# A two-block model on eight cores: order of weight loads at the ends of parts, an earlier split of the keys' tile, moved filler and idle matmuls

## The chip, the cores and the metric

The kernel runs on the 8 cores of one Trainium2 chip, without communication: every core computes 64 of 512 tokens, and for these recomputes what it needs of the earlier ones. The metric is the device time of the slowest core in microseconds. Engines are named TensorE (PE), VectorE (DVE), ScalarE (ACT), GpSimd (POOL) and SyncE (SP), which issues nearly all loads.

## The reference

x is 512 tokens of 1024 channels, float32. What is computed is a chain of residual layers:

```
x = x + gated_deltanet(rms_norm(x)) @ w_out        # 8 heads, dk 128, dv 256, chunked delta rule
k, v = shared_kv(x)                                # 4 heads of 64, window of 128 tokens
x = x + sliding_window_attention(rms_norm(x))      # 32 query heads, bias by distance, sink
x = x + 0.5 * swiglu_ffn(rmsnorm(x))               # part 0, inner width 2816
x = x + pool_mixer(rmsnorm(x))
x = x + 0.5 * swiglu_ffn(rmsnorm(x))               # part 1
x = x + 0.5 * swiglu_ffn(rmsnorm(x))               # part 2
x = x + conformer_conv(rmsnorm(x))                 # pointwise, 31 taps, layer norm, pointwise
x = x + 0.5 * swiglu_ffn(rmsnorm(x))               # part 3
out = rmsnorm(x)
```

## The kernel before

Every float32 product with a weight is made of three: weights and activations are each split in a high part (rounded by ScalarE to fp32r) and a low part (what is left, subtracted by VectorE), and TensorE adds high x high, low x high and high x low. So each weight tile goes through a load by SP, a rounding on ScalarE, a subtraction on VectorE and the products on TensorE. Every engine runs its instructions in the order written; semaphores tie them together.

**First layer (delta rule).** 32 weight tiles of 1 MiB, named by `TILES`, go through a ring of `W_RING` = 5 buffers `w_raw`; tile t lies in buffer `raw_slot(t)` (L101), and the next load into a buffer waits until the products of its last tile are done. "I" tiles are input projections, "F" tiles the output projection of the head pair before ("fed"), "O" tiles (the last two) that of the last pair. The 8 heads go in 4 pairs. `pe_a(i)` writes pair i's own small products in order (squares, key by key `kk`, query by key, transposes, the levels A4/X4, A5/X5, A6/X6 of a triangular inverse, then per chunk v_new, outputs and states), and between them `fill(n)` puts n steps of the next projections, three products each; these go to banks 0 and 1 of PSUM, which ScalarE frees by `take(c)`. `act_a` holds ScalarE's order (`take`, `rounded(k)` for tile k of the pair, copies), `dve_a` VectorE's (`split(k)`, `by_rows` for the inverse, the state). At the end of the last pair `pe_tile` (L580) multiplies the two O tiles: 16 products of two matmuls over four banks, each added to x by `add_chunks` on VectorE (L590).

**Seam.** The buffers of the second half lie over those of the first: `in_raw` over the normalized input, `in_hi` (two buffers) over slots 0 to 3 of the `w_raw` ring, so rounding of input tile 0, the keys' and values' weights, waits in `high_in` until the O tiles' products are done. `pe_keys` transposes x and multiplies tile 0 for two token blocks; `act_keys` and `dve_keys` first round and subtract tile 0 by halves, then split x.

**Second half.** Input tiles (`in`, 57 of 2 MiB, as four transfers of 512 KB) go through a ring of `IN_RAW` = 3 buffers, output tiles (`out`, 57 of 1 MiB) through `OUT_RAW` = 4. Input tile 0 is that of the keys, 1 to 8 of the attention, 9 to 19 of part 0, 20 to 30 of part 1, 31 to 41 of part 2, 42 to 45 of the first pointwise product, 46 to 56 of part 3; output tiles 0 to 7 attention, 8 to 18 part 0, 19 the pool, 20 to 30, 31 to 41, 42 to 45 and 46 to 56 as above. In each part step s multiplies input tile s and, three steps later, output tile s (`OUT_LAG` = 3), so three output tiles and their products remain at the end of a part (its "tail", here counted from the last product of its last input tile to the last of its last output tile). SP's queue has one order for all, made by `load_order` (L283): the tiles are sorted by the place in TensorE's order at which their buffer comes free, then by their own place:

```
order = sorted(use, key=lambda u: (place.get((u[0], u[1] - ring[u[0]]), -1), place[u]))
```

SP waits before each for that buffer; output tiles 1 to 3 also wait for both products of the keys' tile, as `hk_hi` and `hk_lo` lie there. At the end of part 0 that gives ... in 19, out 16, in 20, out 17, in 21, out 18, in 22, out 19. In the attention `pe_b` (L2351) overlaps four stages of eight groups of four heads over steps j = 0 to 10; `act_b` rounds the halves of input tile j + 3 in step j, between the copies and exponentials. `pe_warm` issues idle 128-column matmuls into a bank that nobody reads.

## Time and profile before

| | before |
|---|---|
| median of 3 runs (lowest, highest) | 1200.26 us (1199.3, 1200.75) |
| profiled execution, its own time | 1210.91 us |
| its span, slowest core (6) | 1208.9 us (cores 1175.5 to 1208.9) |
| busy PE, DVE, ACT of the span | 90%, 68%, 56% |
| subtraction of one half of an input tile (L1995 DVE) | 114 times, mean 2288 ns |
| rounding of one half (L1989 ACT) | 114 times, mean 1919 ns |
| chain that ended last | PE 59%, DVE 11%, issue 11%, DMA 8%, ACT 5%, SP's queue 5% |
| busy share of the transfer engines within parts 0, 1 and 2 (slices 22 to 24, 27 to 32 of 40) | 8 or 9 tenths and more |
| bytes loaded | 226.86 MB, mean 188 GB/s |

The page comes from one execution, on the slowest of its cores. "Busy" is the share of the span; a busy TensorE is not one at its peak. The chain that ended last is followed back from the last instruction, at each step to what released it. In rows of the trace, the first numbers are the start (us from the span's start) and the length; `ps` is PSUM, `SPq` the queue of SP. In an answer by windows the numbers are the length of the window, the busy time and the number of instructions of PE, PE's weight loads, DVE, ACT and POOL, then PE's granted clock (1.00 is 2.4 GHz, 0.50 is 1.2 GHz), the busy share of the transfer engines and GB/s.

### The profile page before, as it was taken

What the parts mean: (1) busy time and instruction counts of PE and PEld (TensorE: products, weight loads), DVE (VectorE), ACT (ScalarE), POOL (GpSimd) and SP (SyncE); (2) the same over time, 40 slices, a digit from 0 to 9 for tenths busy, and PEclk for the clock granted to TensorE, in tenths of its full rate; (3) what the DMA queues carried; (4) which work ended last, traced back from release to release, by engine and by line L of the source; (5) the groups of instructions that cost most, each with busy time, mean ns of one, the idle gap of its engine ahead of it and who ended that gap; (6) DMA issues with size and microseconds to landing.
All of it is one profiled execution on the core that took longest, in us unless ns stands there. A gap on an engine that the chain in (4) does not pass through costs nothing.

```text
span 1208.9 us, 17068 instructions; the slowest of 8 cores (1175.5 to 1208.9 us)
## 1 busy us (share of the span) xinstructions
PE 1085.7 (90%) x6725; PEld 904.7 (75%) x6725; DVE 819.8 (68%) x1325; ACT 676.2 (56%) x978; POOL 44.4 (4%) x101
## 2 busy tenths in 40 slices
PE   7989989899989878969988998899969977999996
PEld 6768879788878767747877886778757865798885
DVE  4769567446845643759864875588749865885976
ACT  4664274237324602747763764387549865783764
POOL 4000000000000000101001000000000000000000
PEclk9989998788889989989998998899979998999999
DMA  8324142323313350499844999679989996805993
GB/s 223 102 73 140 37 104 75 100 71 105 102 39 105 123 159 1 120 285 257 283 173 124 317 312 317 227 223 316 316 293 292 314 300 243 276 1 197 312 323 125
DMA packets 128914, 226.86 MB, mean 188 GB/s; under 512 B 7393, under 2 KB 68299, under 8 KB 128835
## 3 DMA queue, kind: packets, MB, share of 16 engines
q1 hardware_dynamic: 125423, 214.69, 55.9%
q0 software_dynamic: 2880, 9.93, 3.6%
q10 hardware_dynamic: 532, 1.15, 0.3%
q8 instruction: 54, 0.88, 0.3%
q14 instruction: 25, 0.20, 0.0%
HBM read 225.14 MB, written 0.61 MB: 187 GB/s over the span
## 4 chain that ended last, share of the span: by engine, by line
PE 59%; DVE 11%; issue 11%; DMA 8%; ACT 5%; SPq 5%; POOL 0%; DVEq 0%; POOLq 0%; ACTq 0%
PE ps L2060 8%; PE ps L576 6%; PE ps L2043 5%; PE ps L2045 5%; PE ps L2044 5%; PE ps L844 4%; PE ps L846 4%; PE ps L845 4%; DMA out_raw<-in_ffn_w_out_dram 4%; PE ps L2152 2%; DVE xT L2766 2%; SPq L1963 2%; SPq L1969 1%; DVE out_lo L2013 1%; DVE w_lo L561 1%
## 5 line engine op out<-in xcount | busy, mean ns | idle before, releaser
L1995 DVE TENSOR_TENSOR in_lo<-in_raw,in_hi 128x2048 fp32r<-128x2048 f32 x114 | 258.6, 2288 | 79.6 <-ACT in_hi L1989 79.5
L1989 ACT ACTIVATE in_hi<-in_raw 128x2048 fp32r<-128x2048 f32 x114 | 216.3, 1919 | 100.5 <-DMA in_raw<-in_ffn_w_in_dram 67.1
L2043 PE MATMUL ps<-in_hi,s_hi 128*128 128x512 f32 x448 | 178.3, 398 | 10.9 <-DVE in_lo L1995 6.7
L2045 PE MATMUL ps<-in_hi,s_lo 128*128 128x512 f32 x448 | 174.8, 390 | 0.0
L2044 PE MATMUL ps<-in_lo,s_hi 128*128 128x512 f32 x448 | 174.6, 390 | 0.0
L844 PE MATMUL ps<-h_hi,w_hi 128*128 128x512 f32 (+2 forms) x368 | 146.0, 397 | 12.9 <-DVE w_lo L561 10.1
L2013 DVE TENSOR_TENSOR out_lo<-out_raw,out_hi 128x2048 fp32r<-128x2048 f32 x55 | 125.6, 2286 | 40.0 <-ACT out_hi L2009 39.9
L846 PE MATMUL ps<-h_hi,w_lo 128*128 128x512 f32 (+2 forms) x368 | 129.6, 352 | 0.0
L845 PE MATMUL ps<-h_lo,w_hi 128*128 128x512 f32 (+2 forms) x368 | 129.5, 352 | 0.0
L2009 ACT ACTIVATE out_hi<-out_raw 128x2048 fp32r<-128x2048 f32 x55 | 104.5, 1906 | 33.8 <-DMA out_raw<-in_ffn_w_out_dram 33.8
L2043 PEld LDWEIGHTS ps<-in_hi,s_hi 128*128 128x128 f32 x448 | 84.2, 188 | 36.5 <-issue 15.6
L2060 PE MATMUL ps<-out_hi,hid_hi 128*128 128x512 f32 x208 | 76.2, 441 | 36.4 <-DVE out_lo L2013 32.7
L2045 PEld LDWEIGHTS ps<-in_hi,s_lo 128*128 128x128 f32 x448 | 84.1, 188 | 18.0
L2044 PEld LDWEIGHTS ps<-in_lo,s_hi 128*128 128x128 f32 x448 | 84.2, 188 | 16.4
L844 PEld LDWEIGHTS ps<-h_hi,w_hi 128*128 128x128 f32 x368 | 74.2, 202 | 24.3 <-DVE w_lo L561 11.3
L845 PEld LDWEIGHTS ps<-h_lo,w_hi 128*128 128x128 f32 x368 | 74.4, 202 | 8.6
L846 PEld LDWEIGHTS ps<-h_hi,w_lo 128*128 128x128 f32 x368 | 74.1, 201 | 8.3
L576 PE MATMUL ps<-att,w_raw 128*128 128x256 f32 x256 | 74.2, 430 | 3.1 <-issue 3.1
L2060 PEld LDWEIGHTS ps<-out_hi,hid_hi 128*128 128x128 f32 x208 | 40.6, 208 | 47.4 <-issue 36.2
L2060 PE MATMUL ps<-out_lo,hid_hi 128*128 128x512 f32 x208 | 72.4, 423 | 0.0
L2060 PE MATMUL ps<-out_hi,hid_lo 128*128 128x512 f32 x208 | 71.4, 418 | 0.0
L576 PEld LDWEIGHTS ps<-att,w_raw 128*128 128x128 f32 x256 | 51.4, 216 | 10.0 <-issue 3.5
(372 smaller groups left out, 1710.0 us busy)
## 6 DMA issues: line engine op xcount, KB each, us to landing
in_raw<-in_ffn_w_in_dram SPq DMA_DIRECT2D x176, 512.0 KB, 10.4
out_raw<-in_ffn_w_out_dram SPq DMA_DIRECT2D x44, 1024.0 KB, 13.9
w_raw<-in_a_w_in_dram SPq DMA_DIRECT2D x24, 1024.0 KB, 7.1
in_raw<-in_b_w_in_dram SPq DMA_DIRECT2D x32, 512.0 KB, 10.3
w_raw<-in_a_w_out_dram SPq DMA_DIRECT2D x8, 1024.0 KB, 5.7
out_raw<-in_b_w_out_dram SPq DMA_DIRECT2D x8, 1024.0 KB, 9.4
in_raw<-in_conv_w_pw_dram SPq DMA_DIRECT2D x16, 512.0 KB, 10.7
bias<-rel_scratch POOLq DMA_DIRECT2D x8, 512.0 KB, 10.3
```

The source lines that it names most:

```text
L576: ins = nc.tensor.matmul(dst, w_raw[:, raw_slot(t), k * D + n * P:k * D + n * P + P], att[:, 2 * a + k], start=k == 0, stop=k == 1)
L844: nc.tensor.matmul(dst, wh[:, w], h_hi[:, k, r], start=k == 0, stop=False)
L845: nc.tensor.matmul(dst, wh[:, w], h_lo[:, k, r], start=False, stop=False)
L846: ins = nc.tensor.matmul(dst, wl[:, w], h_hi[:, k, r], start=False, stop=k == KC - 1)
L1989: nc.scalar.activation(in_half(in_hi[:, n % 2], half, is_wide(n)), in_half(in_raw[:, n % IN_RAW], half, is_wide(n)), ACT.Copy).then_inc(in ...
L1995: nc.vector.tensor_tensor(in_half(in_lo[:, n % IN_RAW], half, is_wide(n)), in_half(in_raw[:, n % IN_RAW], half, is_wide(n)), in_half(in_hi ...
L2009: nc.scalar.activation(out_high_part(o), out_raw[:, o % OUT_RAW], ACT.Copy).then_inc(out_high, 1)
L2013: nc.vector.tensor_tensor(out_lo[:, o % OUT_RAW], out_raw[:, o % OUT_RAW], out_high_part(o).bitcast(F32), ALU.subtract).then_inc(out_low, 1)
L2043: nc.tensor.matmul(dst, high(k), chunk(w_high, k), start=k == 0, stop=False)
L2044: nc.tensor.matmul(dst, high(k), chunk(w_low, k), start=False, stop=False)
L2045: ins = nc.tensor.matmul(dst, low(k), chunk(w_high, k), start=False, stop=k == KC - 1)
L2060: return nc.tensor.matmul(ps[:, 6 + half], h, w[:, k, HALVES[half]], start=first and k == term == 0, stop=last and (k, term) == (1, 2))
```

## The change

`load_order` gets a second condition for some tiles. The first three input tiles of part 1, of part 2 and of the pointwise product become loadable only when the output tile four places before the part's last (for part 1 the pool tile) is multiplied, so in the order they come behind the last output tiles: out 16, out 17, out 18, out 19, in 20, in 21, in 22; likewise ... out 29, out 30, in 31, and out 40, out 41, in 42. At the start output tiles 1 to 3 go behind: in 0, in 1, in 2, out 0, in 3, in 4, out 1, in 5, out 2, in 6, out 3. What SP waits for before each load stays.

The ring of the first layer is turned by two slots, so that the two last F tiles lie where the buffer `in_hi[0]` will be. `high_in` for tile 0 waits for the second of these instead of the last O tile; ScalarE rounds both halves at once ahead of the x chunks, and VectorE subtracts half 0 after the fourth and half 1 after the ninth of the 16 adds.

TensorE gets 16 idle matmuls ahead of the O tiles, with a wait for the last add of a fed product; in the attention's last steps 8 (j = 9), 8 and 16 (j = 10). In pair 0 the filler steps 8, 6 and 51 become 14, 2 and 49. In pairs 1 and 2 ScalarE does `take(0)` before the table load ahead of the inverse's copies instead of after them, and `rounded(4)` behind the first v_new copies instead of ahead of them.

```diff
--- before.py
+++ after.py
@@ -100,7 +100,7 @@
 
 def raw_slot(t):
 
-    return t % W_RING
+    return (t + 2) % W_RING
 
 
 def high_slot(t):
@@ -302,7 +302,14 @@
     part(IN_FF[3], OUT_FF[3], FF_STEPS, 3)
     place = {u: i for i, u in enumerate(use)}
     ring = {"in": IN_RAW, "out": OUT_RAW}
-    order = sorted(use, key=lambda u: (place.get((u[0], u[1] - ring[u[0]]), -1), place[u]))
+    after = {("in", n0 + k): ("out", o - OUT_RAW) for n0, o in ((IN_FF[1], OUT_POOL), (IN_FF[2], OUT_FF[2] - 1), (IN_PW1, OUT_PW2 - 1))
+             for k in range(IN_RAW)}
+    after.update({("out", k): ("in", k) for k in range(1, OUT_RAW)})
+
+    def free(u):
+        return max(place.get((u[0], u[1] - ring[u[0]]), -1), place[after[u]] if u in after else -1)
+
+    order = sorted(use, key=lambda u: (free(u), place[u]))
     assert sorted(order) == sorted([("in", n) for n in range(IN_TILES)] + [("out", o) for o in range(OUT_TILES)])
     return order
 
@@ -900,7 +907,7 @@
                 a_act.wait(pe, f"sq{c}", i)
                 rows = head_tokens(c)
                 a_pe.done(f"ss{c}", mm(ps[:, (6, 7, 4, 5)[c], rows], ones[:], square[:, c, rows], start=True, stop=True))
-            fill(8 if last_pair(i) or first else 14)
+            fill(8 if last_pair(i) else 14)
             for a in heads:
                 a_dve.wait(pe, f"nrm{2 + a}", turn)
                 for c in range(TC):
@@ -911,7 +918,7 @@
                 for c in range(LATE_C, TC):
                     ins = mm(pb(6 + a, c), v(qkv, 2 + a, c), v(qn, a, c), start=True, stop=True)
                 a_pe.done(f"qk{a}", ins)
-            fill(6 if first else 2)
+            fill(2)
             for a in heads:
                 for c in range(TC):
                     ins = tr(pb(2 + a, c), v(qkv, 2 + a, c), ident[:])
@@ -934,7 +941,7 @@
 
             ahead = 1 if last_pair(i) else 2
             for l in range(1, LEVELS) if last_pair(i) else (LEVELS - 1,):
-                fill(ahead if last_pair(i) else 2 if fed else 51)
+                fill(ahead if last_pair(i) else 2 if fed else 49)
                 a_dve.wait(pe, f"T{l - 1}", turn)
                 for k, a, c in combos:
                     for n, r in enumerate(ROWS):
@@ -1027,6 +1034,9 @@
                 a_pe.done(f"os{a}", ins)
             fill()
             if last_pair(i):
+                pe.wait_ge(fed_free, 4 * fed_before(T_END))
+                for _ in range(16):
+                    nc.tensor.matmul(ps[:, 0, 0:P], ident[:], ident[:], start=True, stop=True)
                 for a in heads:
                     pe_tile(pe, a_tile(6 + a, i), a)
 
@@ -1195,6 +1205,7 @@
                 take_z(3)
                 silu_z(1)
                 rounded(3)
+                take(0)
             else:
                 gate_free(0)
                 take_z(0)
@@ -1223,14 +1234,11 @@
             for n, r in enumerate(ROWS):
                 ins = fn(tiles_of(inv_T[r], n), pairs_of(binv_T[r], BK), ACT.Copy)
             a_act.done("dg", ins)
-            if fed:
-                take(0)
             for a in heads:
                 a_pe.wait(act, f"nw{a}", turn)
                 a_act.done(f"nw{a}", fn(neg_wT[:, a], ps[:, 2 + a], ACT.Copy, scale=-1.0))
             if fed:
                 take(1)
-                rounded(4)
             elif first:
                 take(2)
             for c in range(TC):
@@ -1239,6 +1247,8 @@
                     if c:
                         a_pe.wait(act, f"sn{c - 1}{a}", turn)
                     a_act.done(f"vn{c}{a}", fn(v_new[:, a], ps[:, 4 + a, 0:A_DV], ACT.Copy))
+                if c == 0 and fed:
+                    rounded(4)
                 if c == 2 and fed:
                     take(2)
                 if c == (3 if fed else 2):
@@ -1543,8 +1553,12 @@
                 convolved(6)
             else:
                 t = a_tile(6, i)
-                add_chunks(dve, t, range(0, 8))
-                add_chunks(dve, t + 1, range(8))
+                add_chunks(dve, t, range(0, 4))
+                low_in(dve, IN_KV, (0,))
+                add_chunks(dve, t, range(4, 8))
+                add_chunks(dve, t + 1, range(0, 1))
+                low_in(dve, IN_KV, (1,))
+                add_chunks(dve, t + 1, range(1, 8))
 
         def x_load(eng, q):
             eng.dma_start(x_tok_a[:, q], x[0, q * P:q * P + P, :]).then_inc(x_loaded[q], 16)
@@ -1764,7 +1778,7 @@
 
             def rounded(part):
                 act.wait_ge(raw_loaded[0], 16)
-                ins = nc.scalar.activation(w_hi[:, high_slot(0), FIRST[part]], w_raw[:, 0, FIRST[part]], ACT.Copy)
+                ins = nc.scalar.activation(w_hi[:, high_slot(0), FIRST[part]], w_raw[:, raw_slot(0), FIRST[part]], ACT.Copy)
                 ins.then_inc((first_hi, hi_done)[part], 1)
 
             def high(k):
@@ -1812,7 +1826,7 @@
                     dve.wait_ge(first_hi, 1)
                 else:
                     dve.wait_ge(hi_done, 1)
-                v.tensor_tensor(w_lo[:, raw_slot(0), FIRST[part]], w_raw[:, 0, FIRST[part]],
+                v.tensor_tensor(w_lo[:, raw_slot(0), FIRST[part]], w_raw[:, raw_slot(0), FIRST[part]],
                                 w_hi[:, high_slot(0), FIRST[part]].bitcast(F32), ALU.subtract
                                 ).then_inc((first_lo, lo_done)[part], 1)
 
@@ -1983,7 +1997,7 @@
             if n >= 2:
                 act.wait_ge(in_done, n)
             else:
-                a_multiplied(act)
+                multiplied(act, T_END - 3 if n == 0 else T_END - 1)
             for half in halves:
                 act.wait_ge(in_loaded[half][n % IN_RAW], 32 * (n // IN_RAW + 1))
                 nc.scalar.activation(in_half(in_hi[:, n % 2], half, is_wide(n)), in_half(in_raw[:, n % IN_RAW], half, is_wide(n)),
@@ -2210,9 +2224,8 @@
             ins.then_inc(kv_turned, 1)
 
         def act_keys(act):
+            high_in(act, IN_KV)
             for k in range(KC):
-                if k % (KC // 2) == 0:
-                    high_in(act, IN_KV, (k // (KC // 2),))
                 out_added(act, T_END - 1, k)
                 nc.scalar.activation(hk_hi[:, k], xT[:, k, both], ACT.Copy, scale=col("kv_norm", k)).then_inc(hk_high, 1)
             for k in range(KC):
@@ -2244,8 +2257,6 @@
         def dve_keys(dve):
             v = nc.vector
             for k in range(KC):
-                if k % (KC // 2) == 0:
-                    low_in(dve, IN_KV, (k // (KC // 2),))
                 dve.wait_ge(hk_high, k + 1)
                 v.scalar_tensor_tensor(hk_lo[:, k], xT[:, k, both], col("kv_norm", k), hk_hi[:, k].bitcast(F32),
                                        ALU.mult, ALU.subtract).then_inc(hk_low, 1)
@@ -2358,9 +2369,13 @@
                     pe.wait_ge(gate_read, IN_B + B_STEPS)
                     pe.wait_ge(up_read, IN_B + B_STEPS)
                     pe_warm(pe, 20, 0)
+                if j > B_STEPS:
+                    pe_warm(pe, 8, 0)
                 if b_range(j - 3):
                     pe.wait_ge(hid_ready, j - 2)
                     pe_hidden(pe, j - 3)
+                if j == B_STEPS + 2:
+                    pe_warm(pe, 16, 0)
                 if b_range(j - 1):
                     pe_queries(pe, j - 1)
                 if b_range(j - 2):
```

## Rows read from the trace of the kernel before

**Rows 1.** The view of all cores: span, mean granted clock of TensorE.

```profile
core 2: 1196.7 us, clock 0.952
...
core 6: 1208.9 us, clock 0.932
```

**Rows 2.** Windows of core 6: us, busy by engine, granted clock, transfers, GB/s.

```profile
230.00:290.00 60.00, 59.09 (x250) 49.48 (x250) 27.96 (x47) 24.58 (x40) 1.05 (x2) 0.81 0.20 63
496.00:501.00 5.00, 5.00 (x16) 3.94 (x15) 5.00 (x10) 5.00 (x14) 0.00 (x0) 0.66 1.09 192
919.00:985.00 66.00, 64.56 (x292) 52.90 (x290) 55.94 (x35) 59.02 (x81) 0.00 (x0) 1.00 1.00 315
```

**Rows 3.** TensorE by time at the ends of parts 0, 2 and 3.

```profile
739.68 0.39 PE L2045 MATMUL ps<-in_hi,s_lo 128*128 128x512 f32 x1
...
765.87 0.47 PE L2060 MATMUL ps<-out_hi,hid_lo 128*128 128x512 f32 x1
...
985.22 0.39 PE L2045 MATMUL ps<-in_hi,s_lo 128*128 128x512 f32 x1
...
1012.72 0.39 PE L2060 MATMUL ps<-out_hi,hid_lo 128*128 128x512 f32 x1
...
1187.88 0.39 PE L2045 MATMUL ps<-in_hi,s_lo 128*128 128x512 f32 x1
...
1201.89 0.39 PE L2060 MATMUL ps<-out_hi,hid_lo 128*128 128x512 f32 x1
```

**Rows 4.** SP transfers by time: start, us, line, tile.

```profile
732.41 6.48 SPq L1963 DMA_DIRECT2D in_raw<-in_ffn_w_in_dram  x4
738.94 2.93 SPq L1979 DMA_DIRECT2D out_raw<-in_ffn_w_out_dram  x1
...
792.13 7.83 SPq L1963 DMA_DIRECT2D in_raw<-in_ffn_w_in_dram  x7
```

**Rows 5.** ScalarE by time; in brackets the idle time before and its releaser.

```profile
233.02 1.91 ACT L556 ACTIVATE w_hi<-w_raw 128x2048 fp32r<-128x2048 f32 x1
...
526.51 1.91 ACT L1989 ACTIVATE in_hi<-in_raw 128x2048 fp32r<-128x2048 f32 x1 [9.45 <-DMA in_raw<-in_b_w_in_dram]
531.60 1.91 ACT L1989 ACTIVATE in_hi<-in_raw 128x2048 fp32r<-128x2048 f32 x1 [3.18 <-DMA in_raw<-in_b_w_in_dram]
```

**Rows 6.** TensorE by time in the first block and the attention.

```profile
79.28 3.79 PE L907 MATMUL ps<-qkv 128*128 128x128 f32 x16 [5.28 <-DVE qkv L1344]
...
235.62 1.31 PE L1019 MATMUL ps<-v_new,k_dec 128*128 128x256 f32 x4 [0.91 <-ACT v_new L1241]
...
475.15 15.74 PE L576 MATMUL ps<-att,w_raw 128*128 128x256 f32 x64 [3.13 <-issue]
...
491.40 1.96 PE L2190 MATMUL ps<-ident,xT 128*128 128x128 f32 x16 [0.51 <-DVE xT L590]
...
495.70 0.47 PE L2043 MATMUL ps<-in_hi,hk_hi 128*128 128x512 f32 x1 [2.34 <-DVE hk_lo L2250]
...
645.01 0.79 PE L2060 MATMUL ps<-out_hi,hid_hi 128*128 128x512 f32 x1 [2.10 <-DVE hid_lo L2102]
```

**Rows 7.** The chain that ended last: start, us, engine and line or transfer.

```profile
571.73 2.78 PE ps L2060 x12
...
616.56 4.52 PE ps L2152 x40
...
634.11 5.49 PE ps L2060 x12
...
738.94 17.70 DMA out_raw<-in_ffn_w_out_dram
...
991.71 12.57 DMA out_raw<-in_ffn_w_out_dram
...
1028.66 8.88 DMA in_raw<-in_conv_w_pw_dram
```

**Rows 8.** VectorE in order of time, one of the last adds.

```profile
489.20 0.42 DVE L590 TENSOR_TENSOR xT<-xT,ps 128x256 f32<-128x256 f32 x1 [0.44 <-PE ps L576]
```

## The prediction

> **What bounds the kernel now.** I read the view of all cores first: the slowest, core 6, spans 1208.9 us, core 2 1196.7 [rows 1]. The profiled execution took 1210.91 us, so 2.0 us lie around the span; the runs shown have a median of 1200.26 us, which fits a slowest core like core 2. The windows say why core 6 is longer: from 230 to 290 us its granted clock was 0.81 [rows 2]. I add up on core 6 and carry the difference to the median.
>
> Then the waits for transfers, and the rows around each. TensorE is busy 90% of the span; its gaps have few places. **One**: the end of each feed-forward part (0 to 3). In part 0 the last input product starts at 739.68 and the last output product at 765.87: 26.2 us; in part 2 985.22 to 1012.72, 27.5 us; in part 3, behind which nothing is loaded, 1187.88 to 1201.89, 14.0 us [rows 3]. The same instructions take 12.2 to 13.5 us longer where a next part follows. SP's rows say what they wait for: the last output tile of part 0 is issued at 738.94, behind two input tiles of part 1, the later one issued from 732.41 [rows 4], and lands 17.70 us after its issue. **Two**: the start of the attention part. ScalarE, in order, stands 9.45 and 3.18 us before the halves of the fourth input tile [rows 5], since three output tiles that are used much later were issued before it. **Three**: the seam between the two layers of the first block. The out products run 475.15 to 490.9, transposes follow, then TensorE idles 2.34 us until 495.70 for the split of the keys' tile [rows 6].
>
> **The change part by part.**
> *Order of loads, part 0.* An input tile is 2 MiB (2.10 MB), an output tile 1.05 MB. From 919 to 985 us, where the stream of loads never stops, 315 GB/s arrive [rows 2]. Taking 4.19 MB from in front of the last output tile lets it land 4.19/315 = 13.3 us earlier, before TensorE asks for it, so the tail becomes that of part 3: **-12.2 us** (26.2 - 14.0). Next behind it are the split of the next part's first tile on ScalarE and VectorE, which stands ahead of the residual add in VectorE's order: the last output tile landed at 756.64 [rows 7], so at 743.3 now, and behind it the pool tile and tile 20, 3.15 MB, 10 us: 753.3, against an end of the products at 754. It costs 0 to 2 us; I take 0, as pool product and warm-up (20 us to the next part) do not need it.
>
> *The same at the ends of parts 1 and 2, and the convolution.* Here the loads themselves bound. From the first input tile that waits for part 1's first product (issued at 792.13 [rows 4]) to the landing of part 2's last output tile (1004.28, the end of the 12.57 us transfer [rows 7]) 21 input and 18 output tiles came: 62.9 MB in 212.2 us. At 315 GB/s that is 199.7, so 12.4 us were idle. Afterwards two input tiles stand behind: 58.7 MB, 186.3 us, plus half of the idle time (the start of the stream stays, the hole at the start of part 2 is filled, since tiles are now still queued there): 192.5 instead of 212.2, -19.7. But the same two tiles must still come before the last pointwise tile, whose 8.88 us transfer ended at 1037.5 [rows 7]: from the out tile's landing 8.4 MB took 33.3 us (26.6 at 315), and now 12.6 MB take 39.9. So, counted from part 1's start, it comes 19.7 - 6.6 = 13 us earlier, or 17 if the output tiles with their longer rows move faster than 315. Of 19.7 some 5 are given back. I take **-15** (bounds -9 and -21, the rate of the stream at 305 and 325). Part 1's tail alone looks like 12 us more, but in a bound stream it only moves where TensorE waits, to the fourth input tile of part 2.
>
> *Order of loads, attention.* Three output tiles, 3.15 MB, are issued before the fourth input tile; ScalarE got its halves at 526.51 and 531.60 [rows 5]. Now they come behind it. Without the wait ScalarE would take it 9.45 us earlier, and the queries' chain starts 11 to 12 us earlier (9.45 + 3.18 = 12.6, less what VectorE has to do anyway). The chain of the next step also ran at the lower clock (below). The later tiles then need 3.67 MB (a bias block included) per step of 13.4 us (571.73 to 616.56 is three steps and the 4.5 us of an output block with its values [rows 7]), 273 GB/s, near what the stream gives, so some 2 us come back as waits of ScalarE. **-10** (bounds -6 and -12.6).
>
> *Keys' tile.* The ring is turned by two slots so that the tile's buffer is free two tiles earlier; its rounding (3.8 us) goes to ScalarE, idle during the out products, its subtraction (4.6 us, two of 2.29) between the adds on VectorE. Queued behind these are the adds, and behind them TensorE, which has four banks of slack (4 x 0.86 = 3.5 us: an add of 0.42 after 0.44 idle [rows 8]) against 2.3 us a piece: hidden. What is late next is the transposes (1.96 us [rows 6]), which now stand bare. Start of the keys' products: the last add at about 490.9, less what the idle matmuls give (next), plus 2.1.
>
> *Idle matmuls before the out products.* Sixteen at 0.226 us (20 took 4.52 [rows 7]) are 3.6 us in a gap of 3.13 [rows 6], so they delay by 0.5 at 2.4 GHz; they replace the 1.9 us that the first products lost at 1.2 GHz (15.74 against 16 x 0.864 = 13.8). -1.4. Keys' products then start at 492 instead of 495.70, and, without the 2.34 us gap, do not fall to 1.2 GHz: from 496 to 501 the granted clock was 0.66 [rows 2], 5 x 0.34 = 1.7 us lost. 3.7 + 1.7: together **-5.5** (bounds -3.5 and -6). The added wait, for the adds of the pair before, is met since the state steps before it; behind it stand only the out products.
>
> *Idle matmuls in the attention tail.* The last but one output block took 5.49 us against 2.78 in a step at 2.4 GHz [rows 7], and the last, which begins at 645.01 after 2.10 us of idle [rows 6], as long: 5.4 us to win. 8, 8 and 16 idle ones are 1.8, 1.8 and 3.6 us; the gap takes 2.1, so about 3 of the last 5.4 stand on the path, and the rest goes beside VectorE's split. **-1.5** (bounds -4 and +3, if they themselves run at 1.2 GHz).
>
> *ScalarE's order in the fed pairs.* The rounding of tile 4 (1.91 us at 233.02 [rows 5]) stood before the first v_new copies; TensorE waited 0.91 us for these [rows 6]. It now lies behind them, in 3.5 us of idle ScalarE. -0.9 in each of two pairs. take(0) moves into idle time: 0 (at worst +0.5, as a table load now follows it). **-1.8**.
>
> *First pair.* TensorE stood 5.28 us before the products of the keys with themselves, and these ran at 1.2 GHz, 3.79 us [rows 6]. Six of the 65 filler steps (three products each, twelve of which take 2.78 us [rows 7], so 0.7 us) move, 4.2 us, into that gap, warm it (-0.7 at the next VectorE step) and free the bank that ScalarE's take(7) and VectorE's first split waited for (-1.3). **-2** (bounds -4 and 0).
>
> Sum: 12.2 + 15 + 10 + 5.5 + 1.5 + 1.8 + 2 = 48 us. From 1210.91 the profiled execution would come to 1163; from the median 1200.26 the time is **1152 us**.
>
> A rule on the rate: 315 GB/s is what one core got here with all cores loading. The Trainium skill's HBM Reference, section Specifications (TRN2), gives about 358 GB/s per core with both cores of a pair streaming; by it 58.7 MB would take 164 us, and TensorE would bind instead, which is the second case below; the trace disagrees, with 315.
>
> **The rivals.**
> 1. *TensorE binds in parts 1 and 2, not the stream.* Then both tails become 14.0 (-12 and -13.5) and about 1.5 us go in the body: 27 instead of 15, 60 in all: **1140**. For it: nothing but a faster stream; against: the transfer engines are busy nine tenths of the time within parts 1 and 2 (table).
> 2. *The stream binds harder.* If reordering only moves the waits (part 1 to the convolution -6, attention -6, tail of the attention 0): 12.2 + 6 + 6 + 4 + 0 + 1.8 + 1 = 31: **1169**. For it: the same share, and the same bytes.
> 3. *The change doesn't keep TensorE's clock.* If the idle matmuls leave the out products and the two blocks at 1.2 GHz and only cost their time, -1.4, -1.9 and -1.5 become +3.6, 0 and +3: 48 - 11 = 37: **1163**.
> 4. *Slower: the clock of 0.81.* In core 6 it lay over a dense stretch [rows 2], between the two levels. Every TensorE-bound us costs 0.235 more at it. The change takes idle time out of TensorE on all cores at once; if the dense parts from the keys on, about 630 us of TensorE work, ran at 0.81, 148 less the 48 gained is 100: **1300**; it decides from 48/0.235 = 204 us on. Against it: the long dense stretch from 919 to 985 was granted 1.00 [rows 2]. The Trainium skill, TensorE: Matmul & The Clock Gate, Part 1, says that three cores of a die with dense matmuls bring the whole die to 13/16; by that rule the parts would have run at it all along, and the trace shows them at 1.00.
>
> **How the numbers follow.** Forecast 0.48 (own range 1144 to 1161), TensorE-bound 0.12, stream harder 0.23, clock not kept 0.09, slower 0.04; the last 0.04 is for all gains cancelling. The range for 8 in 10 begins at the TensorE-bound case and goes past the harder stream to halfway to what the lower ends of all terms leave (10.2 + 6 + 6 + 3.5 - 3 + 0.9 = 24, or 1177): **1140 to 1173**. A measurement can tell 0.2% (2.4 us) from no change. Faster 0.94, within it 0.02, slower 0.04.
>
> **What would show it.** In the profile after: tails of parts 0, 1 and 2 near 14 us each, if right; part 0's at 14 but waits on `in_raw` behind part 2's start show the stream as bound. SP's issue of each last output tile stands before the next part's input tiles. ScalarE's waits of 9.45 and 3.18 us are below 2. Keys' products start within 3 us of the last out product, none at 1.2 GHz. The two last attention blocks at 2.78 us. The last pointwise tile lands 13 to 17 us earlier relative to part 1's start. I am wrong if the input tiles come so late that part 1's first product waits, if core 2's clock falls under 0.9, or if the stream gives under 300 GB/s.

## The result, and the profile after

The changed kernel takes 1186.65 us (median of 4 runs, 1186.12 to 1190.48) against 1200.26 us for the kernel before (median of 3): ratio 0.9895, 95% interval 0.9868 to 0.9922. That is 14 us of the forecast 48. In some executions, whatever the kernel, the cores of one die are granted a lower clock (a mean down to 0.81) and the time is longer by up to a tenth; these are left out of every time here, and the kernel of *tile 20 ahead* below has one execution left. The profiled execution took 1186.12 us, its slowest core (7) 1184.2.

The page of the changed kernel, busy time and the chain that ended last:

```profile
PE 1070.6 (90%) x6821; PEld 896.1 (76%) x6821; DVE 817.4 (69%) x1325; ACT 676.9 (57%) x978; POOL 44.6 (4%) x101
...
PE 56%; DVE 13%; issue 11%; DMA 11%; ACT 4%; SPq 3%; POOL 0%; DVEq 0%; POOLq 0%; ACTq 0%
```

TensorE is still busy 90%, but transfers rose from 8% to 11% of the chain. All cores, where [rows 1] had 0.932 for core 6:

```profile
core 2: 1176.9 us, clock 0.959
...
core 6: 1170.7 us, clock 0.967
core 7: 1184.2 us, clock 0.961
```

The tails, TensorE in time on core 7; they answer to [rows 3]:

```profile
726.72 0.39 PE L2059 MATMUL ps<-in_hi,s_lo 128*128 128x512 f32 x1
...
740.67 0.40 PE L2074 MATMUL ps<-out_hi,hid_lo 128*128 128x512 f32 x1
...
960.81 0.40 PE L2059 MATMUL ps<-in_hi,s_lo 128*128 128x512 f32 x1
...
974.72 0.40 PE L2074 MATMUL ps<-out_hi,hid_lo 128*128 128x512 f32 x1
```

They are 13.95 and 13.91 us (26.2 and 27.5 before), and part 1's is the same. The mechanism that the change was costed on works; yet two thirds of the sum are missing. To see where, I cut every core's trace at the same products of TensorE and took, for each stretch, the median of the eight cores (us). The landmark of an input tile, of the keys and of a weight is the start of its first product; a "last product" counts to its end. "Attention's rest" below is the fifth row, and the first layer is the second. The columns to the right are runs of the next section: *own load*, *order only*, *old order*, *tile 20 ahead*.

| stretch, from the landmark above to | before | changed | own load | order only | old order | tile 20 ahead |
|---|---|---|---|---|---|---|
| first weight product (from 0) | 24.7 | 36.5 | 24.3 | 24.0 | 24.0 | 23.0 |
| keys' first product | 455.0 | 450.0 | 448.0 | 455.8 | 448.3 | 448.2 |
| input tile 2, first product | 20.5 | 18.9 | 18.9 | 20.5 | 18.9 | 18.9 |
| input tile 4, first product | 32.0 | 20.0 | 19.8 | 20.4 | 30.9 | 19.8 |
| attention's last product | 101.6 | 108.2 | 106.1 | 104.5 | 99.6 | 105.1 |
| part 0's last product | 115.4 | 103.9 | 102.1 | 101.8 | 113.6 | 101.4 |
| part 1's first product | 20.0 | 24.8 | 22.7 | 23.0 | 20.0 | 20.0 |
| part 1's last product | 109.8 | 98.6 | 96.9 | 96.8 | 109.4 | 96.0 |
| part 2's last product | 116.3 | 110.2 | 109.4 | 109.4 | 116.1 | 110.2 |
| last pointwise input tile (45), first product | 26.5 | 31.6 | 30.2 | 31.0 | 26.6 | 30.6 |
| part 3's first product | 65.7 | 68.5 | 67.9 | 67.1 | 65.3 | 67.8 |
| end | 103.6 | 103.5 | 102.7 | 102.5 | 103.0 | 103.6 |
| sum | 1191.1 | 1174.7 | 1149.0 | 1156.8 | 1175.7 | 1144.6 |

The sum of the changed column is 16.4 below before. Five stretches are longer than before, and the one that grew most no step of the prediction had looked at: the start, 11.8 us.

ScalarE's first rounding of tile 0 and TensorE's first weight product in core 2, of the kernel before:

```profile
16.02 1.06 ACT L1767 ACTIVATE w_hi<-w_raw 128x1024 fp32r<-128x1024 f32 x1 [2.57 <-DMA w_raw<-in_a_w_in_dram]
```

```profile
24.50 0.37 PE L1741 MATMUL ps<-h_hi,w_hi 128*128 128x260 f32 x1
```

The same of the changed kernel, with the row of its chain in time (start, us, what) that leads there:

```profile
33.51 1.06 ACT L1781 ACTIVATE w_hi<-w_raw 128x1024 fp32r<-128x1024 f32 x1 [19.08 <-DMA w_raw<-in_a_w_in_dram]
```

```profile
37.58 0.56 PE L1755 MATMUL ps<-h_hi,w_hi 128*128 128x260 f32 x1 [11.87 <-DVE w_lo L1829]
```

```profile
20.58 12.91 DMA w_raw<-in_a_w_in_dram
33.51 1.06 ACT w_hi L1781
```

ScalarE stands 19.08 us. The transfer that releases it is issued at 20.58, and it is the fourth of the ring's first five, not tile 0's, which was issued at 1.7 us and landed at 17.1 (its row in the view of transfers). The line ahead of the rounding is `act.wait_ge(raw_loaded[0], 16)`: the semaphore of slot 0. In the turned ring `raw_slot(0)` is 2, and slot 0 holds tile 3. The diff turned the slot in the operands (`w_raw[:, 0` became `w_raw[:, raw_slot(0)`) and left the wait.

Another stretch is the pool, 24.8 instead of 20.0 (in the cores 20.0 to 31.1; core 2, shown here, is the one with 31.1). SP's queue in core 2:

```profile
704.06 9.69 SPq L1993 DMA_DIRECT2D out_raw<-in_ffn_w_out_dram  x3
723.64 0.37 SPq L1993 DMA_DIRECT2D out_raw<-in_pool_w_dram  x1
724.05 15.84 SPq L1977 DMA_DIRECT2D in_raw<-in_ffn_w_in_dram  x12
```

and the chain of the changed kernel behind it, in time:

```profile
726.87 12.13 DMA in_raw<-in_ffn_w_in_dram
739.02 1.92 ACT in_hi L2003
740.96 2.29 DVE in_lo L2009
743.40 0.57 POOL stats L2147
743.99 0.50 DVE xs L2159
744.53 2.96 PE ps L2648 x16
```

SP issues nothing from 713.8 to 723.6: the pool tile waits for output tile 15's products, and tile 20 is queued behind it. Tile 20 then lands at 739.0, 4.7 us after part 0's last product (734.3), and its split stands in ScalarE's and VectorE's order ahead of the pool's statistics. Within 735 to 765 us TensorE of core 2 is granted 0.72 (the other cores 0.83 to 1.00), so these 16 products also ran at the lower of its two levels: 2.96 us, where 1.95 is their time in *tile 20 ahead*.

```profile
735.00:765.00 30.00, 26.81 (x146) 22.89 (x145) 13.57 (x21) 9.61 (x16) 0.56 (x1) 0.72 0.83 286
865.00:955.00 90.00, 82.11 (x377) 67.57 (x376) 68.47 (x49) 72.72 (x104) 0.55 (x1) 0.96 0.99 316
```

The second line is part 2: the transfer engines are busy 0.99 of it, at 316 GB/s, as in [rows 2]. Its tail fell like the others, from 27.3 to 13.9 us (medians of the cores), but the time from its first product to the last of its input tiles grew from 84.0 to 90.9: half of what the tail gave back came again as waits in the part itself, so the stretch is only 6.1 shorter.

### The profile page after: what moved, and what is told of

It is laid out like the page before. It is cut to its first block, busy times and chain, and to the rows that moved or that the text cites. A ratio compares the mean times of both kernels' runs of the same rounds, so it can differ in the third digit from the quotient of the medians.

```text
span 1184.2 us, 17259 instructions; the slowest of 8 cores (1156.4 to 1184.2 us)
## 1 busy us (share of the span) xinstructions
PE 1070.6 (90%) x6821; PEld 896.1 (76%) x6821; DVE 817.4 (69%) x1325; ACT 676.9 (57%) x978; POOL 44.6 (4%) x101
## 4 chain that ended last, share of the span: by engine, by line
PE 56%; DVE 13%; issue 11%; DMA 11%; ACT 4%; SPq 3%; POOL 0%; DVEq 0%; POOLq 0%; ACTq 0%
PE ps L2074 8%; PE ps L2057 5%; DMA in_raw<-in_ffn_w_in_dram 5%; PE ps L2059 5%; PE ps L2058 5%; PE ps L851 4%; PE ps L853 3%; PE ps L852 3%; PE ps L583 3%; PE ps L2708 3%; PE ps L2166 2%; DVE w_lo L568 2%; DMA in_raw<-in_b_w_in_dram 2%; SPq L1983 2%; DVE in_lo L2009 1%
## 5 line engine op out<-in xcount | busy, mean ns | idle before, releaser
L851 PE MATMUL ps<-h_hi,w_hi 128*128 128x512 f32 (+2 forms) x368 | 141.3, 384 | 15.4 <-DVE w_lo L568 12.6
L852 PE MATMUL ps<-h_lo,w_hi 128*128 128x512 f32 (+2 forms) x368 | 126.4, 343 | 0.0
L2023 ACT ACTIVATE out_hi<-out_raw 128x2048 fp32r<-128x2048 f32 x55 | 104.4, 1904 | 0.1
L851 PEld LDWEIGHTS ps<-h_hi,w_hi 128*128 128x128 f32 x368 | 70.9, 193 | 26.3 <-DVE w_lo L568 14.0
L852 PEld LDWEIGHTS ps<-h_lo,w_hi 128*128 128x128 f32 x368 | 71.2, 194 | 7.9
L2074 PE MATMUL ps<-out_hi,hid_hi 128*128 128x512 f32 x208 | 69.0, 405 | 8.4 <-DVE out_lo L2027 7.2
L583 PE MATMUL ps<-att,w_raw 128*128 128x256 f32 x256 | 66.4, 394 | 0.5 <-DVE xT L631 0.5
L2074 PE MATMUL ps<-out_lo,hid_hi 128*128 128x512 f32 x208 | 66.1, 391 | 0.0
L2074 PE MATMUL ps<-out_hi,hid_lo 128*128 128x512 f32 x208 | 66.0, 391 | 0.0
L1301 DVE SCALAR_TENSOR_TENSOR qkv<-conv_in,cols,qkv 128x512 f32<-128x512 f32 (+1 forms) x96 | 58.8, 679 | 0.0
L568 DVE TENSOR_TENSOR w_lo<-w_raw,w_hi 128x2048 fp32r<-128x2048 f32 x23 | 52.6, 2285 | 7.4 <-ACT w_hi L563 7.4
## 6 DMA issues: line engine op xcount, KB each, us to landing
in_raw<-in_conv_w_pw_dram SPq DMA_DIRECT2D x16, 512.0 KB, 11.2
bias<-rel_scratch POOLq DMA_DIRECT2D x8, 512.0 KB, 11.5
```

The source lines that it names most:

```text
L583: ins = nc.tensor.matmul(dst, w_raw[:, raw_slot(t), k * D + n * P:k * D + n * P + P], att[:, 2 * a + k], start=k == 0, stop=k == 1)
L851: nc.tensor.matmul(dst, wh[:, w], h_hi[:, k, r], start=k == 0, stop=False)
L852: nc.tensor.matmul(dst, wh[:, w], h_lo[:, k, r], start=False, stop=False)
L2023: nc.scalar.activation(out_high_part(o), out_raw[:, o % OUT_RAW], ACT.Copy).then_inc(out_high, 1)
L2074: return nc.tensor.matmul(ps[:, 6 + half], h, w[:, k, HALVES[half]], start=first and k == term == 0, stop=last and (k, term) == (1, 2))
```

## The experiments

Times scatter by about 1% from chip to chip, so I read the stretches of each run's profile first.

**Own load**, the wait alone:

```diff
-                act.wait_ge(raw_loaded[0], 16)
+                act.wait_ge(raw_loaded[raw_slot(0)], 16)
```

> The changed kernel, but in the setup ScalarE waits for the semaphore of tile 0's own slot. Theory: the turned ring left ScalarE waiting for slot 0, in which tile 3 now lies; its first rounding started at 33.5 us in core 2 instead of 16.0, and the first product in the median core at 36.5 instead of 24.7. With the right semaphore the first product comes back to 24 to 26 us and everything behind it moves by the 11.8 us: 1186.65 - 11.8 = 1175 us. Rival: the first tiles themselves come late (two x loads and the small rows crowd the transfer engines), so that the rounding still starts after 30 us and the time stays within 3 us of 1187.

The rounding in core 2 starts at 15.98 us again:

```profile
15.98 1.06 ACT L1781 ACTIVATE w_hi<-w_raw 128x1024 fp32r<-128x1024 f32 x1 [2.12 <-DMA w_raw<-in_a_w_in_dram]
```

First product at 24.3, sum 1149.0. Measured 1161.9 us (median of 3), ratio 0.9716 (0.9544 to 0.9887). The wait is the cause; the rival, late transfers, falls, since the same loads are issued in the same order. The time is 13 us below what I expected, because the other stretches of this profile are shorter too, by 13.5 in sum; they are so in *changed again* as well, without this edit.

**Order only**, on the kernel before, and **old order**, the same lines the other way round on *own load*:

```diff
-    order = sorted(use, key=lambda u: (place.get((u[0], u[1] - ring[u[0]]), -1), place[u]))
+    after = {("in", n0 + k): ("out", o - OUT_RAW) for n0, o in ((IN_FF[1], OUT_POOL), (IN_FF[2], OUT_FF[2] - 1), (IN_PW1, OUT_PW2 - 1))
+             for k in range(IN_RAW)}
...
+    order = sorted(use, key=lambda u: (free(u), place[u]))
```

> The kernel before with the changed load_order and nothing else. Summed over the medians of the segments between the two profiles (fourth input tile -12.0, attention's rest +6.6, part 0 -11.5, pool +4.8, part 1 -11.2, part 2 -6.1, first pointwise product +5.1, rest of the convolution +2.8) the order is worth -21.5: 1179 us. The prediction had 12.2 + 15 + 10 = 37 for it: 1163. Rival: the +6.6 of the attention is from the idle matmuls, then the order gives -25 or more: 1175.

> The changed kernel with the right semaphore of tile 0 and the old load_order. What is left of the change is the first layer (-5.0 by the segments), the keys' products at full clock (-1.6) and the idle matmuls of the attention (unknown, -1.5 by the prediction): 1200.3 - 8 = 1192. If the idle matmuls cost time instead, 1196 or more; if the parts of the order and the rest only add up (no interaction), this run and the order alone together give the gain of the run with both.

The order alone makes 34.3 us of the sums (1191.1 to 1156.8), not 21.5, near the 37 forecast (the two profiles are of different chips); its timed ratio, 0.985 (0.958 to 1.012), is too wide to say more. The rest without the order makes 15.4 of the sums, more than my 8; timed 0.9891 (0.9841 to 0.9941). Together they make 42.1, not 49.7: in the attention (input tile 2 to its last product: 133.6 before) the order gives 8.7, the rest 3.1, and both 7.7. What one part frees there, the other can't use in full; no run shows which wait takes it.

**Tile 20 ahead** of the pool tile, on *own load*:

```diff
     after.update({("out", k): ("in", k) for k in range(1, OUT_RAW)})
+    after[("in", IN_FF[1])] = ("out", OUT_POOL - 1 - OUT_RAW)
```

> As the run with tile 0's own semaphore, and input tile 20 (the first of part 1) is put in the order ahead of the pool tile, behind output tile 18. Theory: the residual add behind part 0 stands behind the split of tile 20 on VectorE; in the median core that cost 4.8 us between part 0's last product and part 1's first (20.0 became 24.8, in core 2 31.1), part of it as pool products at 1.2 GHz. Expected 20.0 again in all cores, 4 to 5 us less than with the semaphore alone: 1170. Rival: the bytes only move, and part 1 then waits for tiles 21 to 23 as much: within 1.5 us of the run with the semaphore alone.

20.0 in every one of the eight cores (20.3 to 24.6 in *own load*), part 1 not longer (96.0): right. SP now issues tile 20 in what was its idle time, and the pool's first products (core 2) wait for nothing:

```profile
696.56 2.85 SPq L1978 DMA_DIRECT2D in_raw<-in_ffn_w_in_dram  x4
705.07 0.37 SPq L1994 DMA_DIRECT2D out_raw<-in_pool_w_dram  x1
```

```profile
722.75 1.95 PE L2649 MATMUL ps<-band,xs 128*128 128x128 f32 x16
```

The one execution that counts took 1155.95 us, so no ratio is given. All runs below but *changed again* start from this kernel. Their times, which decide nothing by themselves: *no pointwise rule* 1160.8 us, *more bytes* 1189.3, *no idle matmuls* 1161.9, *filler back* 1160.1 and *ScalarE's order back* 1160.6 (one execution each for the last two).

**No pointwise rule**:

```diff
-    after = {("in", n0 + k): ("out", o - OUT_RAW) for n0, o in ((IN_FF[1], OUT_POOL), (IN_FF[2], OUT_FF[2] - 1), (IN_PW1, OUT_PW2 - 1))
+    after = {("in", n0 + k): ("out", o - OUT_RAW) for n0, o in ((IN_FF[1], OUT_POOL), (IN_FF[2], OUT_FF[2] - 1))
```

> As the run with tile 20 ahead, without the rule for the end of part 2: the input tiles 42 to 44 of the pointwise product stand ahead of the last output tiles again. Theory: from part 2 on the transfers bind, and moving tiles within their queue only moves the wait; the end of part 2 comes later (its segment 110.2 goes back to 116 or so), but the first pointwise product (30.6) goes back to 26.5, and the two together change by less than 2 us. Rival: the rule is a gain of its own of 4 us or more, as the shorter tail suggests.

Part 2 121.7 (from 110.2), pointwise input 26.6 (from 30.6), to part 3 64.6 (from 67.8): 212.9 against 208.6. My theory said under 2 for the first two; they change by 7.5, so the rival is right: the rule is a gain of its own, 4.3 us net (3.4 against the profiles of *no idle matmuls* and *output tiles later*, which are of the same chip as this run). The 26.6 is what the kernel before has: with the input tiles ahead, TensorE waits for tile 45 in no core, and their lead was bought with a long wait in part 2's tail. Of the 3.2 given back behind it, 1.8 are the first seven of tile 45's eight groups of products, 6.8 us instead of 5.0. They wait for nothing more once they have begun; but with the rule TensorE stood 1.2 to 5.0 us ahead of them, and most of the first three to five groups then ran at the lower level of the clock. In core 2, with the rule, TensorE's longest wait from 965 to 1045 us, and a product right behind it and one later:

```profile
PE ps L2058 <- DVE in_lo L2010: 4.9, 1, 4.9
```

```profile
974.23 0.63 PE L2059 MATMUL ps<-in_lo,s_hi 128*128 128x512 f32 x1
...
979.53 0.39 PE L2060 MATMUL ps<-in_hi,s_lo 128*128 128x512 f32 x1
```

**More bytes**: ten copies of 512 KB from memory to memory during part 2 (left out here: the lines that make the copies' target and a semaphore that nobody waits for):

```diff
+                        if IN_FF[2] <= t < IN_PW1:
+                            sp.dma_start(more[t - IN_FF[2]], src[:, 0:2]).then_inc(more_done, 16)
```

> As the run with tile 20 ahead, plus ten copies of 512 KB from one place of the chip's memory to another, one ahead of each of the first ten input tiles of part 2, which nobody waits for. If the transfers bind there, each costs at least 0.524 MB / 315 GB/s = 1.7 us, 17 us from part 1's end to the last pointwise input tile (110.2 + 30.6 in the run with tile 20 ahead). If TensorE binds and the waits are of single tiles, the copies fit into the slack: under 4 us.

Part 2 takes 139.3 (from 110.2) and the pointwise input 31.3 (30.6): 29.8 us for ten copies. Part 1, where there are none, stays at 96.8 (96.0). That alone leaves open whether the part had slack that dearer copies used up first. The packets settle it: the time that all packets of a core took, shared among its 16 engines, is 754.7 us with the copies and 724.1 to 726.1 in the profiles of *tile 20 ahead*, *no pointwise rule*, *no idle matmuls* and *output tiles later*, 1 to 3 (medians of the cores): some 30 us more, as much as the time. Part 2 is bound by transfers. Core 2, part 2:

```profile
832.00:971.00 139.00, 106.36 (x451) 82.34 (x450) 84.60 (x61) 89.02 (x119) 0.54 (x1) 0.90 0.97 291
```

**No idle matmuls**:

```diff
-                pe.wait_ge(fed_free, 4 * fed_before(T_END))
-                for _ in range(16):
-                    nc.tensor.matmul(ps[:, 0, 0:P], ident[:], ident[:], start=True, stop=True)
...
-                if j > B_STEPS:
-                    pe_warm(pe, 8, 0)
...
-                if j == B_STEPS + 2:
-                    pe_warm(pe, 16, 0)
```

> As the run with tile 20 ahead, without all the idle matmuls that the change adds. By the prediction the ones ahead of the O tiles are worth 1.4 us before the keys' products (448.2 becomes 449.6), and those of the attention's last steps 1.5 (105.1 becomes 106.6). Rival: TensorE's gaps there are the waits for VectorE and ScalarE, and the idle ones only fill them: no change within 0.5 us in both segments. Second rival: they stand in the way, and both segments get shorter.

The long stretches move by 0.7 (448.9) and 3.3 (108.4), but those scatter by as much between runs. The products of the O tiles don't; core 2, with the idle ones (changed kernel) and without:

```profile
466.99 13.98 PE L583 MATMUL ps<-att,w_raw 128*128 128x256 f32 x64
```

```profile
455.83 15.74 PE L584 MATMUL ps<-att,w_raw 128*128 128x256 f32 x64 [3.13 <-issue]
```

Same durations in all cores to 0.3 us, and the stretch ahead of them is 9.2 with and 8.9 without: 1.5 us, 1.4 forecast. The last two output blocks of the attention in core 2, chain of the changed kernel and of this run:

```profile
617.32 3.03 PE ps L2074 x12
...
627.71 2.76 PE ps L2074 x12
```

```profile
606.04 4.58 PE ps L2072 x12
615.92 4.61 PE ps L2072 x12
```

From the third last block's end to the last block's, median of the cores, 20.0 with and 22.7 without: 2.7 us, forecast 1.5. Other pairs give less: 20.0 in *own load* against 21.4 in *order only*, on one chip, is 1.4; all medians with the idle ones lie between 20.0 and 21.6, those without between 21.4 and 23.0. What they do for the last block is the same in every core of the eleven profiles with them: 3.0 us, against 4.6 to 5.4. The last but one takes 3.0 in 54 of these 88 cases and 4.5 to 4.6 in 34, in six of eight cores of the last run. Both rivals fall.

**Filler back**, and, a run of its own, **ScalarE's order back**:

```diff
-            fill(8 if last_pair(i) else 14)
+            fill(8 if last_pair(i) or first else 14)
...
-            fill(2)
+            fill(6 if first else 2)
...
-                fill(ahead if last_pair(i) else 2 if fed else 49)
+                fill(ahead if last_pair(i) else 2 if fed else 51)
```

```diff
-                take(0)
...
+            if fed:
+                take(0)
...
+                rounded(4)
...
-                if c == 0 and fed:
-                    rounded(4)
```

> As the run with tile 20 ahead, with the first pair's filler steps 8, 6 and 51 of the kernel before. The prediction had 2 us for the move. The segments from the first product to pair 1's products of the keys with themselves, between the kernel before (55.1 + 3.8 + 48.4 + 48.3 = 155.6) and the run with the old order (56.2 + 2.1 + 47.9 + 49.0 = 155.2), say 0.4. Expected here 155.6, and the 3.8 us of the first products of keys back; by the prediction 157 or more.

> As the run with tile 20 ahead, with take(0) and rounded(4) where the kernel before has them. The stretch from pair 1's keys to the first states took 51.3 us before and 48.9 in the run with tile 20 ahead, the same stretch of pair 2 49.7 and 48.9, and the one from there to the last pair's keys 58.8 and 60.3. Theory: the first two are this edit (-2.4 and -0.8) and the third gives 1.5 of it back, so here 51.3, 49.7 and 58.8, in all 1.7 us longer. Rival: the loads of the turned ring do it, then all three stay.

Filler back: from the first weight product to pair 1's keys 156.4 (55.6 + 3.8 + 48.7 + 48.3) against 154.7 (55.9 + 2.1 + 48.0 + 48.7): the move is worth 1.7 us, nearer to the prediction's 2 than to the 0.4 that I had read from two runs. The other profiles agree: as one stretch it takes 156.4 to 156.7 in the three without the move and 153.9 to 155.9 in the eleven with it. ScalarE's order back: 51.1, 49.8 and 58.8: as expected. The move gives 2.2 and 0.9 in the two fed pairs and takes 1.5 back on the way to the last pair; there TensorE, in core 3 with the move, has a wait of 2.5 us that it doesn't have without:

```profile
PE ps L949 <- DVE b_wide L1408: 2.5, 1, 2.5
```

**Output tiles later**, first 1 to 3, then 1 to 7 (`range(1, B_STEPS)`), each one input tile further back. What was to be tested: ScalarE in the attention of *own load*, core 2, waits for the halves of input tile 5,

```profile
511.62 1.92 ACT L2003 ACTIVATE in_hi<-in_raw 128x2048 fp32r<-128x2048 f32 x1 [3.04 <-DMA in_raw<-in_b_w_in_dram]
...
517.23 1.91 ACT L2003 ACTIVATE in_hi<-in_raw 128x2048 fp32r<-128x2048 f32 x1 [1.62 <-DMA in_raw<-in_b_w_in_dram]
```

and TensorE's next step comes 19.4 us after the last (510.44 to 529.80) instead of 14.

```diff
-    after.update({("out", k): ("in", k) for k in range(1, OUT_RAW)})
+    after.update({("out", k): ("in", k + 1) for k in range(1, OUT_RAW)})
```

> As the run with tile 20 ahead; output tiles 1, 2 and 3 go one input tile further back (out 1 behind input tile 5 instead of 4, and so on). Theory: of the 12 us that the fourth and fifth input tiles gain, 6.5 come back because the sixth (tile 5) lands no earlier than before (511.5 and 517.1 us in core 2, against 512.1 and 516.7 with the old order), with output tile 1 and the band of the bias ahead of it; the fifth step of the attention then took 19.4 us instead of 14. With output tile 1 behind, tile 5 lands 1.05 MB / 315 GB/s = 3.3 us earlier and the attention's rest goes from 105.1 to 102. Rival: the stream is short for all steps, and the wait goes to tile 6 or 7: 105 as before.

> The changed kernel with tile 0's own semaphore, tile 20 ahead of the pool tile, and output tiles 1 to 7 of the attention one input tile further back (with 1 to 3 alone the attention's rest took 103.1 us, and the last input tile of the attention was still 1.7 us late in core 2 behind output tile 4). Expected: attention's rest 102 to 103, all else as with 1 to 3 alone: 1153 us, 3.5% below the kernel before and 2.7% below the changed kernel.

With 1 to 3 the attention's rest takes 103.1 (tile 20 ahead: 105.1), with 1 to 7 103.9: the first is worth about 2, short of the 3.3; the second adds nothing. Neither reaches the 99.6 of the old order. The steps say why. The one to input tile 5, 20.5 us (median of the cores) in *tile 20 ahead*, takes 14.2 in both, near the 14.0 of the kernel before: output tile 1 ahead of input tile 5 was the cause. But a later wait takes most of it back: with 1 to 3 the step to input tile 8 takes 15.4 instead of 13.4, with 1 to 7 the one behind it 27.6 instead of 24.3, where ScalarE now stands up to 4.9 us for the first input tile of part 0. So the rival, the wait goes to a later tile, is right for a large part. Times: 1153.13 us, ratio 0.9626 (0.9464 to 0.9789), and 1154.4 us, ratio 0.9618 (0.9546 to 0.969). Both are clear of the kernel before.

**Changed again**, the changed kernel with no edit, on the same chip as the last:

> The changed kernel itself once more, on the chip on which the next run is timed, to have its segments beside it. All theories: first product at 36.5, the segments as in its first profile (pool 24.8, attention's rest 108.2), 1.0 to 1.5% below the kernel before.

1170.29 us, ratio 0.9766 (0.9703 to 0.9829), so here the changed kernel gains twice as much as in its first measurement; I had expected 1.0 to 1.5%. First product at 35.1, so the fault is the same; but the attention's rest is 104.4 (108.2), the pool 22.0 (24.8), part 0 101.8 (103.9), the first layer 447.5 (450.0): the stretches that hang on when a transfer lands. *Output tiles later*, 1 to 7, was timed beside it on this chip: its three corrections together are worth 1170.3 - 1154.4 = 15.9 us, 11.8 at the start and 2.0 in the pool; what is left of the sums is within their scatter.

## Why the prediction was wrong, by its own steps

Against the first profile the stretches fall short of the forecast by 31.6 us (48 - 16.4): 11.8 at the start, 2.6 in the first block, the keys' products and the last part, 6.1 in the attention with its tail, 0.7 in part 0, 4.8 at the pool, 5.6 from part 1 to the convolution. Term by term:

- **What was not in the sum: 11.8.** The prediction took the turn of the ring as free ("The ring is turned by two slots so that the tile's buffer is free two tiles earlier") and never followed the other users of slot 0. The wait stands as an unchanged line next to a changed one in the diff. Shown by *own load* (36.5 to 24.3 us) and, on a second chip, by 35.1 against 23.3. No rival covered it; that the change might not do what it says was thought of only for the clock.
- **Part 0's tail, -12.2**: -11.5 in the first profile, -12 to -14 in the later ones. Right, and the median tail is 13.9 to 14.0 in every part. The step that failed is the next sentence, "I take 0, as pool product and warm-up (20 us to the next part) do not need it": they do, through the statistics behind the split. And tile 20 was put at 0.7 us ahead of the products' end by a stream without a gap, where SP really stood 10 us for output tile 15's buffer; it landed 4.7 us behind it. 4.8 us in the first profile and 2.0 to 3.0 in the others, shown by *tile 20 ahead*. The in-between step was seen and priced at 0 to 2; the bound was too narrow. The prediction had named a wait of part 1's first product as a sign of being wrong, and it came.
- **Parts 1 and 2 through the convolution, -15**: -9.4 (318.3 to 308.9), just above the bound of -9, and -13.7 in *tile 20 ahead* (304.6), which is not the pool's doing: *own load* and *changed again* have 304.4 without that edit. The step "here the loads themselves bound" holds for part 2 (*more bytes*, and a transfer share of 0.99) but not for part 1, which takes 96.0 (to 0.1) in five cores of *tile 20 ahead*, its tail of 14.0 and TensorE's body of 82, as part 3's. So part 1 gained its whole tail, 11.2 to 13.8, and the stream gave some back later, at the pointwise product (+5.1) and behind it (+2.8). The give-back was in the working, put at "some 5"; it measured 7.9. Part 2 had 316 GB/s in core 2, and 307 to 321 in the eight. The Trainium skill's HBM Reference, section Specifications (TRN2), has about 358 GB/s per core with both cores of a pair streaming; the trace after disagrees as the one before did.
- **Attention's order, -10 (bounds -6 and -12.6)**: -12.0 up to input tile 4, as the rows of the wait said, then +6.6: with the idle matmuls' share in it (23.0 to 20.0), the order is worth about -2.4 in the first profile and -8.7 alone (*order only*). The step that failed is "some 2 us come back": the sixth input tile landed no earlier than before (511.5 and 512.1 in core 2 of *own load* and *old order*), and the step that needs it took 23.1 us in the first profile and 20.3 in *own load*, where it had taken 14.0 (medians of the cores). A mean rate of 273 GB/s per step hid it: the part of this tile that ended its second half's wait, issued at 499.92 in core 2 of *own load*, landed 17.2 us later, behind two input tiles and output tile 1 (5.2 MB) that were issued from 482.88 on. *Output tiles later* shows that output tile 1 was the cause: without it in front the step takes 14.2.
- **Keys' tile and the idle matmuls ahead of the O tiles, -5.5**: the products of the O tiles -1.8, +0.3 ahead of them, from their end to the keys' products -2.6 (the gap of 2.3 us is gone), the keys' products -1.6: 5.7. Right, hidden subtractions included.
- **Attention's tail, -1.5**: -1.4 to -3.0 by the pair of profiles. The mechanism is right for the last block in every core, but "the two last attention blocks at 2.78 us" came for the last but one in six of eight cores, and in two of eight in the last run.
- **ScalarE's order, -1.8**: -1.6, close by luck: the two pairs gave 3.1 where 1.8 was forecast, and 1.5 came back ahead of the last pair, where the working had no term. **First pair, -2**: -1.7. Right in size, though most of it is in the keys' products themselves (3.8 to 2.1). In the first profile the whole first block is only 5.0 shorter (455.0 to 450.0), where 7.5 was forecast; the later profiles with the same first block have 446.2 to 448.3.

The rivals: "TensorE binds in parts 1 and 2" was half true, for part 1. "The stream binds harder" came nearest in size for the attention and the pointwise product. The clock not kept came only for the last but one block of the attention in some cores, and the clock of 0.81 not at all in this kernel's executions: in the profile no core's mean is under 0.959, against 0.932 for core 6 before, and part 2's window was granted 0.96 in all eight cores. By the Trainium skill (TensorE: Matmul & The Clock Gate, Part 1) three cores of a die with dense matmuls bring the whole die to 13/16; this profile does not show it.

On the second chip the same changed kernel took 1170.29 us, which lies inside the stated range of 1140 to 1173, with the fault at the start still in it: had that chip come first, the number would have looked right and the working would have been no better.

Open: why the change gives 14 us on one chip and 35 on the other. It is not that one chip is faster, for the kernel before took 1200.26 us on the first and 1205.43 on the second. It was not tried to settle.

## What to carry to other kernels

When a buffer ring is turned or renumbered, list every line that names a slot by number, semaphores first: a wait that names the old slot here was met by a later load, and nothing but the profile's first rows told of its 11.8 us. When transfers are put later to let another come earlier, look up who stands behind the delayed tile's first use in each engine's order, and compute its landing from when its buffer frees, not from the mean rate. A stretch-by-stretch table of medians over the cores shows what a ratio of slowest cores hides; before a difference of 1 or 2 us in it is believed, look at the same stretch in every other run that leaves it alone.

## What the runs showed of the hardware

A memory-to-memory copy of 512 KB cost 2.9 us of a transfer-bound part (29.1 us in part 2 for ten), where 0.524 MB at 315 GB/s would be 1.7: such copies took the transfer engines longer than loads of the same size, 29 to 31 us more of their time for ten.

Eight to 24 idle matmuls ahead of a block did not always keep its clock. The last output block of the attention (16 right ahead of it, 8 a little earlier) took 3.0 us in all cores of eleven profiles, against 4.6 to 5.4 without them; the last but one (8 ahead) 3.0 in 54 of 88 cases and 4.5 to 4.6 in the rest. Sixteen ahead of the O tiles made these 13.98 us in every core, against 15.5 to 15.7, for 0.3 us more on the path ahead of them.

A wait of 1.2 to 5.0 us ahead of tile 45's products cost 1.8 us more behind it, as the first of them ran at 0.63 us instead of 0.39.
